# An encoder trunk with routed experts on one core: the scale and the 1/rms of the second norm moved out of x1's transposes into the router's weights and logits

## The chip, the cores and the metric

One core of one Trainium2 chip runs the whole kernel. The metric is the device time of one execution in microseconds, the median of three runs. Times inside the kernel come from one profiled execution and are counted from its first instruction.

## What is computed

A trunk of one layer over 512 tokens of 1024 columns, in fp32. The change lies between the first half of the layer, which ends with the sum x1, and the experts:

```
x1  = x + g1 * (y @ w_out)                                  # y: conv heads and spatial-gating heads
h2  = x1 / rms(x1) * norm2_g * (1 + sc2) + sh2              # sc2, sh2 from the conditioning vector
scores = sigmoid(h2 @ router_w)                             # 16 experts in 4 groups of 4
# the group with the highest sum of two (scores + router_b), in it the two highest experts;
# their weights are the two scores, divided by their sum
x2  = x1 + g2 * sum_e combine[:, e] * (silu(h2 @ w_gate[e]) * (h2 @ w_up[e])) @ w_down[e]
out = x2 / rms(x2) * final_g
```

## The kernel before, in words

Everything is written by hand: one program for each engine, semaphores between them, each engine strictly in the order written. P is 128, T = 4 token tiles, K = 8 column tiles, E = 16 experts. The big products take fp32 operands as two parts, hi and lo, and three products (`three`, lines 1326 to 1328). Weights come through a ring of 12 units of 1 MB, loaded on SP's queue; ScalarE writes the hi part of each half unit, a piece (`w_hi`, line 583), and GpSimd (up to piece 27) or VectorE (`low`, line 1040, two pieces at a time) the lo part. A unit is loaded again when TensorE has used its pieces (`piece_used`).

The stretch that matters here:

- `chunk(5)` and `chunk(6)` are the output projection's left and right 512 columns. `add_projection` (lines 921, 922) makes x1 in `xs`, the right half's four tiles as their banks get ready.
- ScalarE squares and roots each token tile (lines 674, 677). VectorE inverts, writes a diagonal of 1/rms (`scale_identity`, line 927), and TensorE multiplies x1's tiles by it (`turn_tile`, line 1421): a transpose that scales. Five of the eight column tiles are then scaled by 1 + sc2 and shifted on ScalarE (line 684), three on VectorE (line 952), into `h2T`.
- Ahead of its three, VectorE also scales the token rows (`scale_tokens`, line 933); GpSimd adds the shift (line 509) and stores them to `h2_dram` on its own queue.
- Eight products give the logits in four partial sums (line 1441); `lgT` is copied (line 959), folded (line 1445), and ScalarE takes the exponential (line 689). VectorE's router follows (lines 968 to 1013); TensorE counts ranks (lines 1452, 1455) after ten idle products that keep its clock up (line 1321); one-hots of places (line 1026) give the list of tokens of each expert (line 1462, `tok_of`, line 1031).
- GpSimd then gathers expert 0's and 1's rows from `h2_dram` into `x_rows`. VectorE splits four units of expert 0's weights (`low`, line 1040). TensorE turns expert 0's rows (`turn_rows`, line 1469); ScalarE and VectorE split them into `xT_hi` and `xT_lo` (lines 697, 1049); `in_proj(-1)` multiplies by gate and up weights.
- While expert 0 runs, VectorE computes the combine weights, one more `low` and the row numbers, and then `turned_low(3)`, expert 1's `xT_lo`. From there each step of the loop is one expert: its gate and up products, the expert before's down product, and the turn of the next one's rows.

## Time and profile before

| | us |
|---|---|
| median of three runs (568.99 to 570.47) | 569.04 |
| the profiled execution | 568.8 |
| its span, first to last instruction | 567.0 |
| TensorE busy | 524.4 (92%) |
| VectorE busy | 449.5 (79%) |
| ScalarE busy | 303.0 (53%) |
| GpSimd busy | 135.8 (24%) |

The span is 1.8 us shorter than the execution, which holds start and end besides. Busy shares are means over stages with different limits. For this change the stretch from about 205 to 275 us is to be read, and there the chain of waits: it names for every moment the engine that the end waited for.

### The profile page before, as it was taken

How to read it: one execution, taken by the hardware profiler on the slowest of the kernel's cores; microseconds unless marked ns; L12 is line 12 of the kernel's file. 1: busy time of each engine (PE TensorE's matmuls, PEld its weight loads, DVE VectorE, ACT ScalarE, POOL GpSimd, SP SyncE). 2: the span in 40 equal slices, each digit the busy share in tenths (PEclk: the TensorE clock that was granted, in tenths of full speed). 3: DMA queues.
4: the chain of work that ended last, by engine and by line, in shares of the span. 5: the costliest groups of instructions: out<-in, count | busy, mean ns of one | idle time of the engine just before them, and what ended most of it. 6: DMA issues, size and time to landing. Idle time of an engine off the chain costs nothing.

```text
span 567.0 us, 6891 instructions
## 1 busy us (share of the span) xinstructions
PE 524.4 (92%) x2418; PEld 408.9 (72%) x2419; DVE 449.5 (79%) x461; ACT 303.0 (53%) x376; POOL 135.8 (24%) x89
## 2 busy tenths in 40 slices
PE   1789999999969998869999999999999999999984
PEld 0258888887857875447788888888888888888741
DVE  1149996886846439696999999999999999999737
ACT  3156414131161026316877887778877788777513
POOL 0029963261263307250101111011110111000050
PEclk9999999999979999989999999999999999999998
DMA  8999729725994324128999999999999999991084
GB/s 336 410 394 412 285 75 355 306 82 184 407 418 137 120 75 149 75 93 311 328 385 392 396 411 422 407 407 409 408 419 423 422 398 403 422 400 72 37 311 173
DMA packets 35450, 171.11 MB, mean 302 GB/s; under 512 B 4362, under 2 KB 5458, under 8 KB 20068
## 3 DMA queue, kind: packets, MB, share of 16 engines
q1 hardware_dynamic: 27840, 151.04, 67.4%
q0 software_dynamic: 4032, 14.68, 6.8%
q10 hardware_dynamic: 3556, 5.09, 2.6%
q8 instruction: 14, 0.23, 0.2%
q14 instruction: 8, 0.07, 0.0%
HBM read 158.73 MB, written 12.08 MB: 301 GB/s over the span
## 4 chain that ended last, share of the span: by engine, by line
PE 82%; DVE 8%; DMA 5%; ACT 2%; POOL 1%; SPq 1%; issue 1%; ACTq 0%; DVEq 0%; POOLq 0%
PE bank L1326 24%; PE bank L1328 24%; PE bank L1327 24%; DMA ring<-in_w_ada 3%; PE bank L1469 2%; PE bank L1321 2%; DVE ring_lo L1040 2%; DVE h_tok L933 2%; DMA y_back<-y_dram,row_of 1%; PE bank L1495 1%; PE bank L1289 1%; PE bank L1372 1%; DVE out_sb L1228 1%; PE bank L1266 1%; POOL y_back L548 0%
## 5 line engine op out<-in xcount | busy, mean ns | idle before, releaser
L583 ACT ACTIVATE w_hi<-ring 128x1024 fp32r<-128x1024 f32 x220 | 218.5, 1059 | 55.7 <-DMA ring<-in_w_in 24.2
L1040 DVE TENSOR_TENSOR ring_lo<-ring,w_hi 128x2048 fp32r<-128x2048 f32 x96 | 215.5, 2286 | 12.9 <-ACT w_hi L583 12.9
L1326 PE MATMUL bank<-w_hi,xT_hi 128*128 128x512 f32 x256 | 102.6, 401 | 2.9 <-DVE xT_lo L1049 2.5
L475 POOL TENSOR_TENSOR ring_lo<-ring,w_hi 128x1024 fp32r<-128x1024 f32 x28 | 78.3, 2825 | 95.6 <-ACT w_hi L583 95.6
L1328 PE MATMUL bank<-ring_lo,xT_hi 128*128 128x512 f32 x256 | 100.9, 394 | 0.0
L1327 PE MATMUL bank<-w_hi,xT_lo 128*128 128x512 f32 x256 | 100.8, 394 | 0.0
L480 POOL COPY tok_now<-tok_of 128x1 int32 (+1 forms) x16 | 14.8, 926 | 194.0 <-PE bank L1469 180.9
L1326 PEld LDWEIGHTS bank<-w_hi,xT_hi 128*128 128x128 f32 x256 | 48.9, 191 | 13.4 <-DVE xT_lo L1049 3.0
L1328 PEld LDWEIGHTS bank<-ring_lo,xT_hi 128*128 128x128 f32 x256 | 48.6, 190 | 10.5
L1327 PEld LDWEIGHTS bank<-w_hi,xT_lo 128*128 128x128 f32 x256 | 48.7, 190 | 9.6
L1326 PE MATMUL bank<-w_hi,hT_hi 128*128 128x512 f32 x128 | 51.4, 401 | 4.6 <-POOL ring_lo L475 4.5
L1326 PE MATMUL bank<-w_hi,fT_hi 128*128 128x512 f32 x128 | 51.5, 403 | 0.0
L1327 PE MATMUL bank<-w_hi,hT_lo 128*128 128x512 f32 x128 | 50.7, 396 | 0.0
L1328 PE MATMUL bank<-ring_lo,hT_hi 128*128 128x512 f32 x128 | 50.6, 395 | 0.0
L1328 PE MATMUL bank<-ring_lo,fT_hi 128*128 128x512 f32 x128 | 50.0, 391 | 0.0
L1327 PE MATMUL bank<-w_hi,fT_lo 128*128 128x512 f32 x128 | 50.0, 391 | 0.0
L825 DVE SCALAR_TENSOR_TENSOR ring<-ring,vcols 128x2048 f32<-128x2048 f32 x14 | 43.3, 3095 | 6.3 <-DMA ring<-in_w_ada 5.2
L1326 PE MATMUL bank<-hT_hi,w_hi 128*128 128x512 f32 x96 | 37.7, 393 | 0.0
L1328 PE MATMUL bank<-hT_lo,w_hi 128*128 128x512 f32 x96 | 37.4, 390 | 0.0
L1327 PE MATMUL bank<-hT_hi,ring_lo 128*128 128x512 f32 x96 | 37.4, 390 | 0.0
L697 ACT ACTIVATE xT_hi<-bank 128x512 fp32r<-128x512 f32 x32 | 17.4, 596 | 32.9 <-PE bank L1469 32.9
L1326 PEld LDWEIGHTS bank<-w_hi,hT_hi 128*128 128x128 f32 x128 | 24.6, 192 | 12.3 <-issue 6.1
(222 smaller groups left out, 677.5 us busy)
## 6 DMA issues: line engine op xcount, KB each, us to landing
ring<-in_exp_w_gate SPq DMA_DIRECT2D x32, 1024.0 KB, 8.2
ring<-in_exp_w_up SPq DMA_DIRECT2D x32, 1024.0 KB, 7.5
ring<-in_exp_w_down SPq DMA_DIRECT2D x32, 1024.0 KB, 8.5
ring<-in_w_ada SPq DMA_DIRECT2D x24, 1024.0 KB, 14.4
ring<-in_w_in SPq DMA_DIRECT2D x10, 1024.0 KB, 18.3
y_dram<-y_rows SPq DMA_DIRECT2D x15, 512.0 KB, 8.9
ring<-in_w_out SPq DMA_DIRECT2D x4, 1024.0 KB, 11.9
xs<-in_x ACTq DMA_DIRECT2D x4, 512.0 KB, 6.6
```

Of the source, the lines that this page charges most:

```text
L475: nc.gpsimd.tensor_tensor(low_of_piece(p), raw_of(p), w_hi[:, p % SLOTS, :].bitcast(F32), ALU.subtract).then_inc(lo_pool, 1)
L480: nc.gpsimd.tensor_copy(tok_now[:, parity:parity + 1], tok_of[:, bass.ds(e, 1)]).then_inc(pool_step, 1)
L583: nc.scalar.activation(w_hi[:, p % SLOTS, :], raw_of(p), ACT.Copy).then_inc(hi_ready, 1)
L697: nc.scalar.activation(xT_hi[:, 4 * half:4 * half + 4, :], bank_k(4 + half), ACT.Copy).then_inc(s_xThi, 1)
L825: ins = v.scalar_tensor_tensor(out=unit, in0=unit, scalar=vcols[:, k:k + 1], in1=ring[:, ada_units[q][k - 1] % RING, :], op0=ALU.mult, op1 ...
L933: v.scalar_tensor_tensor(out=h2_tok[t // 2][:, t % 2, :], in0=xs[:, t, :], scalar=r2[:, t:t + 1], in1=scale2_b[:], op0=ALU.mult, op1=ALU.m ...
L1040: v.tensor_tensor(ring_lo[u][:], ring[:, u, :], w_hi[:, p % SLOTS:p % SLOTS + 2, :].bitcast(F32) .rearrange("p a n -> p (a n)"), ALU.subtr ...
L1321: mm(bank[:, b, :], ident[:], xs[:, 0, 0:BANK], start=True, stop=True)
L1326: mm(out_ap, a_hi, b_hi, start=first, stop=False)
L1327: mm(out_ap, a_lo, b_hi, start=False, stop=False)
L1328: return mm(out_ap, a_hi, b_lo, start=False, stop=last)
L1469: m = nc.tensor.transpose(bank[:, 4 + k // 4, (k % 4) * P:(k % 4 + 1) * P], x_rows[:, parity, :].rearrange("p (q k) -> p k q", k=K)[:, k, ...
```

## The change

x1 is transposed as it is (`turn_x1`, with the identity, in transpose mode), the left four column tiles before the statistics and before the right half is there. The scale 1 + sc2 goes into the router's weights `rw`, the shift into one sum per expert (`shift_sum`), and 1/rms on the logits of each token tile. The statistics are split: left squares during `chunk(6)`, right squares after. Token rows are made in three parts: left times scale on VectorE during `chunk(6)`, right times scale on GpSimd, and `finish_tokens` on VectorE (times 1/rms, plus shift) at three places of its queue: row 0 ahead of the copy of the logits, row 1 while TensorE counts ranks, rows 2 and 3 behind new one-hots of expert 0 (`onehot0`). SP stores them. Expert 0's rows are no longer gathered and turned: TensorE multiplies the finished token rows, which are still in SBUF, by `onehot0` (`pick_tokens`) and gets them turned. The gather starts with experts 1 and 2. On VectorE, the weight splits for expert 0 other than the first now come behind expert 0's `xT_lo`. The clock-keeping products are nine instead of ten, and the five ahead of the first turn are gone. SP also loads the router's bias, formerly on ScalarE's queue. The diff's core:

```diff
+                if u == FIRST_MOE_UNIT + RING - 1:
+                    sp.wait_ge(s_x1, 2 * T)
+                    sp.dma_start(rb_b[:], router_b.rearrange("(a e) -> a e", a=1).broadcast_to([P, E])).then_inc(rb_in, 16)
+                    for t in range(T):
+                        sp.wait_ge(s_h2b, H2_DONE[t])
+                        sp.dma_start(h2_dram[t * P:(t + 1) * P, :], h2_tok[t][:]).then_inc(s_h2st, 16)
...
+            for t in range(T):
+                pool.wait_ge(s_x1, T + t + 1)
+                if t == 2:
+                    pool.wait_ge(piece_used, FIRST_MOE_PIECE)
+                nc.gpsimd.tensor_tensor(h2_tok[t][:, BANK:D], xs[:, t, BANK:D], scale2_b[:, BANK:D],
+                                        ALU.mult).then_inc(s_h2a, 1)
...
-            for t in range(T):
-                pool.wait_ge(s_h2a, t + 1)
-                h2_t = h2_tok[t // 2][:, t % 2, :]
-                nc.gpsimd.tensor_tensor(h2_t, h2_t, shift2_b[:], ALU.add).then_inc(s_h2b, 1)
-                pool.wait_ge(s_h2b, t + 1)
-                pool.dma_start(h2_dram[t * P:(t + 1) * P, :], h2_t).then_inc(s_h2st, 16)
...
+            for e in (1, 2):
+                take(e, e % 2)
+            for e in (1, 2):
+                pool.wait_ge(pool_step, e + 1)
+                gather(e % 2)
...
+            for t in range(T):
+                act_e.wait_ge(s_x1, t + 1)
+                nc.scalar.activation(bank[:, 4 + t, :], xs[:, t, 0:BANK], ACT.Square,
+                                     accum_out=ss2_left[:, t:t + 1]).then_inc(s_sq2a, 1)
...
+                nc.scalar.activation(bank[:, b, :], xs[:, t, BANK:D], ACT.Square,
                                      accum_out=ss2[:, t:t + 1]).then_inc(s_sq2, 1)
                 act_e.wait_ge(s_sq2, t + 1)
-                nc.scalar.activation(ss2[:, t:t + 1], ss2[:, t:t + 1], ACT.Sqrt, bias=epsc,
+                nc.scalar.activation(ss2[:, t:t + 1], ss2[:, t:t + 1], ACT.Sqrt, bias=ss2_left[:, t:t + 1],
                                      scale=1.0 / D).then_inc(s_std2, 1)
...
+            for t in range(T - 1):
+                right_rms(t, t)
+            for k in (0, 1, 2, 3, 6):
+                act_e.wait_ge(s_x1T, k + 1)
+                nc.scalar.activation(x1T[:, k, :], bank[:, k_bank(k), :], ACT.Copy).then_inc(s_x1T_act, 1)
+            act_e.wait_ge(s_x1T_act, 5)
+            right_rms(T - 1, 7)
...
-            act_e.dma_start(rb_b[:], router_b.rearrange("(a e) -> a e", a=1).broadcast_to([P, E])).then_inc(rb_in, 16)
-            for n, k in enumerate(K2_ORDER[:5]):
-                act_e.wait_ge(s_x2T, n + 1)
-                nc.scalar.activation(h2T[:, k, :], bank[:, k, :], ACT.Identity, bias=mod2[:, k:k + 1],
-                                     scale=mod2[:, 8 + k:9 + k]).then_inc(s_h2T, 1)
...
+            high1(28)
+            act_e.wait_ge(s_logit, T)
+            nc.scalar.activation(rt(0), rt(26), ACT.Exp, scale=-1.0).then_inc(s_exp2, 1)
...
-            def scale_tokens(t):
-                dve.wait_ge(s_sq2, t + 1)
-                if t == 2:
-                    dve.wait_ge(piece_used, FIRST_MOE_PIECE)
-                v.scalar_tensor_tensor(out=h2_tok[t // 2][:, t % 2, :], in0=xs[:, t, :], scalar=r2[:, t:t + 1], in1=scale2_b[:],
-                                       op0=ALU.mult, op1=ALU.mult).then_inc(s_h2a, 1)
+            def scale_left(t):
+                to = h2_tok[t][:, 0:BANK] if t < 2 else left23[:, t - 2, :]
+                link(v.tensor_tensor(to, xs[:, t, 0:BANK], scale2_b[:, 0:BANK], ALU.mult))
...
+                for to, scaled, shift in parts:
+                    v.scalar_tensor_tensor(out=to, in0=scaled, scalar=r2[:, t:t + 1], in1=shift,
+                                           op0=ALU.mult, op1=ALU.add).then_inc(s_h2b, 1)
...
             for t in range(T):
+                scale_left(t)
...
+            v.tensor_tensor(rw[:, :, 0:E], rw[:, :, 0:E], columns_of(mod2[:, 8:16]), ALU.mult).then_inc(s_rws, 1)
+            for t in range(T):
                 add_projection(1, t)
-                if t >= 2:
-                    scale_identity(t - 2)
-            for t in (2, 3):
-                scale_identity(t)
-            for t in range(T):
-                scale_tokens(t)
-            for n in range(3):
-                k = K2_ORDER[5 + n]
-                dve.wait_ge(s_x2T, 5 + n + 1)
-                v.tensor_scalar(h2T[:, k, :], bank[:, k, :], mod2[:, 8 + k:9 + k], mod2[:, k:k + 1],
-                                ALU.mult, ALU.add).then_inc(s_h2T_dve, 1)
-
+            for k in (4, 5, 7):
+                dve.wait_ge(s_x1T, k + 1)
+                v.tensor_copy(x1T[:, k, :], bank[:, k_bank(k), :]).then_inc(s_x1T_dve, 1)
+            dve.wait_ge(s_std2, T - 1)
+            link(v.reciprocal(r2[:, 0:T - 1], ss2[:, 0:T - 1]))
+            finish_tokens(0)
...
+            for half in range(2):
+                dve.wait_ge(s_lgT, 1)
+                v.tensor_copy(lgT[:, 2 * half * P:2 * (half + 1) * P], bank[:, 4, 2 * half * P:2 * (half + 1) * P]).then_inc(s_lgTs, 1)
...
-            dve.wait_ge(s_lgT, 1)
-            v.tensor_copy(lgT[:], bank[:, 4, :]).then_inc(s_lgTs, 1)
+            for t in range(T):
+                dve.wait_ge(s_lg, t // 2 * 2 + 2)
+                v.scalar_tensor_tensor(out=routing[:, 26, t * E:(t + 1) * E], in0=bank[:, 1 + t // 2 * 2, t * E:(t + 1) * E],
+                                       scalar=r2[:, t:t + 1], in1=shift_logit, op0=ALU.mult, op1=ALU.add).then_inc(s_logit, 1)
...
+            finish_tokens(1)
             dve.wait_ge(s_rank, 1)
...
+            place0 = routing[:, 25, 8:8 + T]
...
+            for t in range(T):
+                v.tensor_scalar(onehot0[:, t, :], slot_iota[:], 1.0, place0[:, t:t + 1], ALU.add, ALU.is_equal).then_inc(s_oh0, 1)
+            for t in (2, 3):
+                finish_tokens(t)
...
-            dve.wait_ge(s_idx, 1)
-            v.tensor_copy(tok_of[:], bank[:, 3, 0:E]).then_inc(s_tok, 1)
...
-            for n in range(0, 8, 2):
-                low(FIRST_MOE_PIECE + n, FIRST_MOE_PIECE + n + 1)
...
+            low(FIRST_MOE_PIECE, FIRST_MOE_PIECE + 1)
+            turned_low_half(0, 1, picked(0))
+            dve.wait_ge(s_idx, 1)
+            v.tensor_copy(tok_of[:], bank[:, 3, 0:E]).then_inc(s_tok, 1)
+            turned_low_half(1, 2, picked(1))
+            link(v.scalar_tensor_tensor(out=rt(15), in0=bank[:, 2, 0:T * E], scalar=1.0, in1=mask16[:], op0=ALU.add, op1=ALU.mult))
+            link(v.tensor_scalar(rankm[:], rt(15), -1.0, None, ALU.add))
+            for n in range(2, 8, 2):
+                low(FIRST_MOE_PIECE + n, FIRST_MOE_PIECE + n + 1)
...
-            turned_low(1)
...
-            def turn_tile(t, ks):
-                for k in ks:
-                    m = mm(bank[:, k, t * P:(t + 1) * P], xs[:, t, k * P:(k + 1) * P], diag2[:, t, :], start=True, stop=True)
-                    if t == T - 1:
-                        m.then_inc(s_x2T, 1)
-
-
+            def turn_x1(k, t):
+                m = nc.tensor.transpose(bank[:, k_bank(k), t * P:(t + 1) * P], xs[:, t, k * P:(k + 1) * P], ident[:])
+                if t == T - 1:
+                    m.then_inc(s_x1T, 1)
+
+            pe.wait_ge(s_x1, T)
+            pe.wait_ge(s_sq2a, T)
+            for k in range(4):
+                for t in range(T):
+                    turn_x1(k, t)
+            pe.wait_ge(s_x1, 2 * T - 1)
+            pe.wait_ge(s_sq2, T - 1)
             for t in range(T - 1):
-                pe.wait_ge(s_diag2, t + 1)
-                turn_tile(t, range(4, 8))
+                for k in (4, 5, 6):
+                    turn_x1(k, t)
             pe.wait_ge(s_x1, 2 * T)
-            for t in range(T - 1):
-                turn_tile(t, range(0, 4))
-            pe.wait_ge(s_diag2, T)
-            turn_tile(T - 1, K2_ORDER)
-
-            pe.wait_ge(rw_in, 16)
-            for n, k in enumerate(K2_ORDER):
-                if n < 5:
-                    pe.wait_ge(s_h2T, n + 1)
-                else:
-                    pe.wait_ge(s_h2T_dve, n - 4)
-                m = mm(bank[32 * (k % 4):32 * (k % 4) + 32, 4, :], rw[:, k, :], h2T[:, k, :], start=(n < 4), stop=(n >= 4))
+            for k in (4, 5, 6):
+                turn_x1(k, T - 1)
+            for t in range(T):
+                turn_x1(7, t)
+
+            pe.wait_ge(s_rws, 1)
+            for k, kept, count in ((0, s_x1T_act, 1), (1, s_x1T_act, 2), (2, s_x1T_act, 3), (3, s_x1T_act, 4),
+                                   (4, s_x1T_dve, 1), (5, s_x1T_dve, 2), (6, s_x1T_act, 5), (7, s_x1T_dve, 3)):
+                pe.wait_ge(kept, count)
+                m = mm(bank[32 * (k % 4):32 * (k % 4) + 32, 4, :], rw[:, k, :], x1T[:, k, :], start=(k < 4), stop=(k >= 4))
             m.then_inc(s_lgT, 1)
-            pe.wait_ge(s_lgTs, 1)
-            for t in range(T):
-                m = mm(bank[:, 1, t * E:(t + 1) * E], lgT[:, t * P:(t + 1) * P], fold[:, 0:E], start=True, stop=True)
-            m.then_inc(s_lg, 1)
-
-            keep_clock_up(6, 10)
+            mm(bank[:, 6, 0:E], one_col.broadcast_to([P, P]), shift_sum[:], start=True, stop=True).then_inc(s_shift, 1)
+            for t in range(T):
+                pe.wait_ge(s_lgTs, t // 2 + 1)
+                mm(bank[:, 1 + t // 2 * 2, t * E:(t + 1) * E], lgT[:, t * P:(t + 1) * P], fold[:, 0:E], start=True, stop=True).then_inc(s_lg, 1)
+
+            keep_clock_up(5, 9)
             pe.wait_ge(s_mask, 1)
             for t in range(T):
                 for s in range(t + 1):
@@ -1454,6 +1523,23 @@
             for s in range(T):
                 m = mm(bank[:, 2, T * E:T * E + E], ones16[:], mask16[:, s * E:(s + 1) * E], start=(s == 0), stop=(s == T - 1))
             m.then_inc(s_rank, 1)
+
+            def pick_tokens(k, t, b, col):
+
+                return mm(bank[:, b, col:col + P], h2_tok[t][:].rearrange("p (q k) -> p k q", k=K)[:, k, :],
+                          onehot0[:, t, :], start=(t == 0), stop=(t == T - 1))
+
+
+            for t in range(T):
+                pe.wait_ge(s_oh0, t + 1)
+                pe.wait_ge(s_h2b, H2_DONE[t])
+                for k in range(4):
+                    m = pick_tokens(k, t, 4 + k, 0)
+            m.then_inc(s_xrTh, 1)
+            for k in range(4, K):
+                for t in range(T):
+                    m = pick_tokens(k, t, 1, (k - 4) * P)
+            m.then_inc(s_xrTh, 1)
 
             pe.wait_ge(s_tokval, 2)
             for n in range(2 * T):
@@ -1506,8 +1592,6 @@
                     m.then_inc(piece_used, 1)
 
 
-            keep_clock_up(6, 5)
-            turn_rows(0, 16)
             in_proj(-1, 0, range(0, 4), 0, 2)
             in_proj(-1, 0, range(4, 8), 1, 2)
             turn_rows(1, 16)
@@ -1521,7 +1605,7 @@
                 in_proj(h, i, range(4, 8), 2 * par + 1, tokens)
                 if turn:
                     pe.wait_ge(s_fTlo, i * 2 + (h + 1))
-                    turn_rows(h % 2, i * 16 + 32)
+                    turn_rows(h % 2, i * 16 + (16 + 16 * h))
                 else:
                     pe.wait_ge(s_fTlo, i * 2 + (h + 1))
                 if not (isinstance(i, int) and i == 0 and h == 0):
```

On TensorE, from the end of `chunk(6)` to the clock-keeping products, before (xs is x1, rw the router's weights, diag the diagonals):

```order
L1421 MATMUL bank<-diag_89,xs 128x128 [waits diag2_ready]
L1421 MATMUL bank<-diag_89,xs 128x128 x3
L1421 MATMUL bank<-diag_89,xs 128x128 [waits x1_ready]
L1421 MATMUL bank<-diag_89,xs 128x128 x11
L1421 MATMUL bank<-diag_89,xs 128x128 [waits diag2_ready]
L1421 MATMUL bank<-diag_89,xs 128x128 x7
L1441 MATMUL bank<-h2T,rw 32x512 [waits h2T_ready,router_w_in]
L1441 MATMUL bank<-h2T,rw 32x512 [waits h2T_ready] x4
L1441 MATMUL bank<-h2T,rw 32x512 [waits h2T_ready_dve] x3
L1445 MATMUL bank<-fold,lgT 128x16 [waits logits_kept]
L1321 MATMUL bank<-xs,ident 128x512 x10
```

and now:

```order
L1486 MATMUL bank<-ident,xs 128x128 [waits x1_left_squares,x1_ready]
L1486 MATMUL bank<-ident,xs 128x128 x15
L1486 MATMUL bank<-ident,xs 128x128 [waits x1_squares,x1_ready]
L1486 MATMUL bank<-ident,xs 128x128 x8
L1486 MATMUL bank<-ident,xs 128x128 [waits x1_ready]
L1486 MATMUL bank<-ident,xs 128x128 x6
L1510 MATMUL bank<-x1T,rw 32x512 [waits x1T_kept,router_scaled]
L1510 MATMUL bank<-x1T,rw 32x512 [waits x1T_kept] x3
L1510 MATMUL bank<-x1T,rw 32x512 [waits x1T_kept_dve] x2
L1515 MATMUL bank<-fold,lgT 128x16 [waits logits_kept] x4
L1387 MATMUL bank<-xs,ident 128x512 x9
```

The transposes no longer wait for a diagonal of VectorE; the first 16 wait for nothing of the right half, and the fold waits for halves of lgT.

On VectorE, from the token values (tok_val) to the split of expert 0's weights (ring_lo) and rows (xT_lo), before:

```order
L1013 TENSOR_TENSOR tok_val<-routing,tok_id 128x64 x2
L1021 TENSOR_TENSOR routing<-routing,bank 128x64 [waits rank_done]
L1021 TENSOR_TENSOR routing<-routing,bank 128x64
L1024 TENSOR_REDUCE routing<-routing 128x8 [waits expert_counts_kept]
L1026 TENSOR_SCALAR onehot<-slot_iota,routing 128x128 [waits dve_step]
L1026 TENSOR_SCALAR onehot<-slot_iota,routing 128x128 x7
L1031 CAST tok_of<-bank 128x16 [waits tokens_found]
L1040 TENSOR_TENSOR ring_lo_52<-ring,w_hi 128x2048 [waits hi_ready,dve_step]
L1040 TENSOR_TENSOR ring_lo_53<-ring,w_hi 128x2048 [waits hi_ready]
L1049 TENSOR_TENSOR xT_lo<-bank,xT_hi 128x512 [waits xT_hi_ready] x2
```

and now:

```order
L1063 TENSOR_TENSOR tok_val<-routing,tok_id 128x64 x2
L967 SCALAR_TENSOR_TENSOR h_tok_83<-h_tok_83,st,shift_b 128x1024 [waits h2_right_scaled]
L1070 SCALAR_TENSOR_TENSOR routing<-bank,mask_122 128x4 [waits rank_done]
L1074 TENSOR_SCALAR onehot_104<-slot_iota,routing 128x128 [waits dve_step]
L1074 TENSOR_SCALAR onehot_104<-slot_iota,routing 128x128 x3
L967 SCALAR_TENSOR_TENSOR h_tok_84<-left_86,st,shift_b 128x512 [waits h2_right_scaled]
L967 SCALAR_TENSOR_TENSOR h_tok_84<-h_tok_84,st,shift_b 128x512
L1082 TENSOR_TENSOR routing<-routing,bank 128x64 x2
L1095 TENSOR_TENSOR ring_lo_52<-ring,w_hi 128x2048 [waits hi_ready]
L1100 TENSOR_TENSOR xT_lo<-bank,xT_hi 128x512 [waits xT_hi_ready]
L1100 TENSOR_TENSOR xT_lo<-bank,xT_hi 128x512 [waits xT_hi_ready]
L1095 TENSOR_TENSOR ring_lo_53<-ring,w_hi 128x2048 [waits hi_ready,dve_step]
```

Token rows 1 to 3 (h_tok) and expert 0's one-hots have moved into this queue, three of the four weight splits behind expert 0's xT_lo.

## Rows read from the trace of the kernel before

**Rows 1.** The chain that ended last, 205 to 275 us: start us, us, what.

```profile
212.83 0.70 DVE xs L922
...
215.46 9.21 DVE h_tok L933 x4
224.66 0.73 DVE h2T L952
...
225.44 2.50 PE bank L1441 x6
...
228.03 0.70 DVE lgT L959
...
229.84 8.68 PE bank L1321 x20
...
242.14 8.89 DVE ring_lo L1040 x4
251.03 0.61 DVE xT_lo L1049
```

**Rows 2.** VectorE's timeline, 203 to 276: start, us, engine, line, operation, [idle before <-releaser].

```profile
207.71 0.70 DVE L921 TENSOR_TENSOR bank<-bank,g_b 128x512 f32<-128x512 f32 x1 [16.36 <-PE bank L1328]
...
230.13 0.20 DVE L968 TENSOR_SCALAR routing<-routing 128x64 f32<-128x64 f32 x1 [1.41 <-ACT routing L689]
...
237.19 0.35 DVE L1013 TENSOR_TENSOR tok_val<-routing,tok_id 128x64 f16<-128x64 f32 x2
238.89 0.35 DVE L1021 TENSOR_TENSOR routing<-routing,bank 128x64 f32<-128x64 f32 x2 [1.35 <-PE bank L1455]
...
239.60 1.66 DVE L1026 TENSOR_SCALAR onehot<-slot_iota,routing 128x128 f16<-128x128 f32 x8
...
241.54 0.17 DVE L1031 CAST tok_of<-bank 128x16 int32<-128x16 f32 x1 [0.21 <-PE bank L1462]
...
258.21 2.29 DVE L1040 TENSOR_TENSOR ring_lo<-ring,w_hi 128x2048 fp32r<-128x2048 f32 x1 [2.26 <-ACT w_hi L583]
...
266.33 1.29 DVE L1049 TENSOR_TENSOR xT_lo<-bank,xT_hi 128x512 fp32r<-128x512 f32 x2 [1.99 <-ACT xT_hi L697]
...
272.54 1.11 DVE L1146 TENSOR_SCALAR last_pick<-slot_iota,rankm,comb 128x128 f32<-128x128 f32 x4
```

**Rows 3.** Line 933 (token rows scaled): duration ns min/median/max, first and last start.

```profile
L933 DVE SCALAR_TENSOR_TENSOR h_tok<-xs,st,scale_b x4: 1276/2324/3517, 215.5 to 221.1; 128x1024 f32<-128x1024 f32 x4
```

**Rows 4.** Timeline of TensorE, 211 to 276 us.

```profile
211.26 0.39 PE L1328 MATMUL bank<-ring_lo,hT_hi 128*128 128x512 f32 x1
...
213.97 6.52 PE L1421 MATMUL bank<-diag,xs 128*128 128x128 f32 x56 [0.57 <-DVE diag L927]
...
248.92 1.23 PE L1469 MATMUL bank<-ident,x_rows 128*128 128x128 f32 x8 [3.02 <-DMA x_rows<-h_dram,tok_now]
251.69 0.80 PE L1326 MATMUL bank<-w_hi,xT_hi 128*128 128x512 f32 x1 [1.54 <-DVE xT_lo L1049]
...
265.07 1.04 PE L1469 MATMUL bank<-ident,x_rows 128*128 128x128 f32 x8
267.08 0.50 PE L1326 MATMUL bank<-w_hi,xT_hi 128*128 128x512 f32 x1 [0.97 <-DVE xT_lo L1049]
...
270.56 0.47 PE L1326 MATMUL bank<-w_hi,xT_hi 128*128 128x512 f32 x1 [0.43 <-DVE ring_lo L1040]
```

**Rows 5.** Timeline of ScalarE, 203 to 276 us.

```profile
249.67 1.11 ACT L697 ACTIVATE xT_hi<-bank 128x512 fp32r<-128x512 f32 x2 [14.85 <-PE bank L1469]
```

**Rows 6.** Timeline of GpSimd, 203 to 276 us.

```profile
221.20 2.37 POOL L509 TENSOR_TENSOR h_tok<-h_tok,shift_b 128x1024 f32<-128x1024 f32 x1
```

**Rows 7.** Busy time by stretch: five engines, granted clock, DMA share, GB/s.

```profile
249.90:256.70 6.80, 5.26 (x14) 3.96 (x13) 5.54 (x19) 1.94 (x3) 2.31 (x3) 0.50 0.28 95
161.10:167.90 6.80, 4.54 (x11) 3.62 (x12) 3.35 (x1) 4.99 (x6) 6.80 (x4) 0.50 1.02 424
297.25:315.00 17.75, 17.75 (x86) 14.89 (x86) 17.43 (x14) 13.88 (x16) 2.38 (x2) 1.00 1.01 399
```

More of the change, by code:

```diff
@@ L104, in trunk_kernel @@
     shift2_b = at("shift2_b", A_AT + 4 * KB, [P, D], F32)
[L105 removed]
+    h2_tok = [at(f"h2_tok{t}", base, [P, D], F32) for t, base in
+              enumerate((B_AT, B_AT + 4 * KB, HT_AT + 24 * KB, HT_AT + 28 * KB))]
+    left23 = at("left23", S_AT, [P, 2, BANK], F32)
     wsT = at("wsT", S_AT, [P, H, P], F32)
@@ L258, in bank_k, with picked, k_bank @@
             return bank[:, b, :].rearrange("p (k n) -> p k n", n=P)
+        def picked(half):
+            return bank[:, 4:8, 0:P] if half == 0 else bank_k(1)
+        def k_bank(k):
+            return (k + 4) % 8
         row_f, over_f, place_f = routing[:, 23, 0:2 * T], routing[:, 24, :], routing[:, 25, 0:2 * T]
@@ L686, in _ @@
-            for p in range(28, 31):
-                high1(p)
-            act_e.wait_ge(s_lg, 1)
-            nc.scalar.activation(rt(0), bank[:, 1, 0:T * E], ACT.Exp, scale=-1.0).then_inc(s_exp2, 1)
-            for p in range(31, 36):
+            for t in range(T - 1):
[3 more added lines that the diff above has]
+                nc.scalar.activation(x1T[:, k, :], bank[:, k_bank(k), :], ACT.Copy).then_inc(s_x1T_act, 1)
@@ L691, in _ @@
+            act_e.wait_ge(s_x1T_act, 5)
+            right_rms(T - 1, 7)
+            nc.scalar.activation(rsp[:, 0:1], epsc, ACT.Exp)
+            high1(28)
+            act_e.wait_ge(s_logit, T)
+            nc.scalar.activation(rt(0), rt(26), ACT.Exp, scale=-1.0).then_inc(s_exp2, 1)
+            for p in range(29, 36):
                 high1(p)
@@ L941, in _ @@
             for t in range(T):
[L942 to L953 removed]
+                scale_left(t)
+            dve.wait_ge(rw_in, 16)
+            dve.wait_ge(s_mod2, 2)
+            link(v.tensor_tensor(rw_shift[:], rw[:, :, 0:E], columns_of(mod2[:, 0:8]), ALU.mult))
+            link(v.tensor_reduce(shift_sum[:], rw_shift[:].rearrange("p k e -> p e k"), AX.X, ALU.add))
+            v.tensor_tensor(rw[:, :, 0:E], rw[:, :, 0:E], columns_of(mod2[:, 8:16]), ALU.mult).then_inc(s_rws, 1)
+            for t in range(T):
+                add_projection(1, t)
+            for k in (4, 5, 7):
[4 more added lines that the diff above has]
+            finish_tokens(0)
+            for half in range(2):
+                dve.wait_ge(s_lgT, 1)
+                v.tensor_copy(lgT[:, 2 * half * P:2 * (half + 1) * P], bank[:, 4, 2 * half * P:2 * (half + 1) * P]).then_inc(s_lgTs, 1)
+            dve.wait_ge(s_shift, 1)
+            shift_logit = rw_shift[:, 0, :]
+            link(v.tensor_copy(shift_logit, bank[:, 6, 0:E]))
+            dve.wait_ge(s_std2, T)
+            link(v.reciprocal(r2[:, T - 1:T], ss2[:, T - 1:T]))
             dve.wait_ge(s_late, 4)
```

79 lines of the change are left out of this document (42 added, 37 removed).

## The prediction

> **What bounds the kernel now.** I read the chain of waits first. From the end of the output projection to the first product of expert 0 it leaves TensorE: the last sum of x1 ends at 213.53, then VectorE scales token rows for 9.21 us ahead of its three columns of h2T, and logits, clock-keeping and the router's small steps follow [rows 1]. TensorE starts expert 0 at 251.69, 40 us after its last projection product at 211.26 + 0.39 [rows 4]. From expert 1 on, TensorE is the bound: in one step of 17.75 us it is busy for 17.75, VectorE for 17.43 [rows 7], and the only later gap that the chain shows is the 0.43 us at 270.56 [rows 4]. So what the change gains or loses up to about 270 stays to the end.
>
> The second view is VectorE's timeline. Its first step of the router is at 230.13, and the first half of expert 1's xT_lo at 266.33 [rows 2]. Between the two it does not stop for long: 1.35 for the ranks, 0.21 for the token list, 2.26 and 1.99 for ScalarE. The four weight splits of 8.89 us lie just where expert 0's tokens are gathered [rows 1], so the 3.02 us that TensorE waited for that gather [rows 4] was mostly hidden: x_rows arrived at 248.92, VectorE was free at 251.03 [rows 1].
>
> **The change part by part**, against the profiled execution of 568.8 us (span 567.0), which is 0.24 under the median of the runs, 569.04.
>
> *x1.* VectorE's four sums of the right half no longer have reciprocals and diagonals between them. The last bank is ready at 211.65 [rows 4]; the two sums take 0.62 + 0.70 [rows 1], so x1 ends at about 213.1 instead of 213.53. Left squares, left products and the router's scaled weights run ahead of that, under the second half of the projection, where VectorE sits idle for 16.36 us [rows 2] and ScalarE for longer. GpSimd's four right products are half of its 1024-column row of 2.37 [rows 6], 1.2 each, done by 214.5.
>
> *x1 to the router.* 32 raw transposes replace 32 products with a diagonal, which were 64 instructions, since a plain fp32 product is two (56 in 6.52, 0.116 each [rows 4]). Eight raw transposes are eight instructions in 1.04 [rows 4], so 32 take 3.7 and, because the left ones need no statistics, run from 211.5 to 215.2. VectorE copies three columns at 0.70 each (the price of its lgT copy [rows 1]) from 214.5 to 216.5; ScalarE's five at 0.55 (two in 1.11 [rows 5]) end before. From the last copy to lgT lay 1.2: three logit products took 2.50 [rows 1], one alone is between 0.83 and 2.50, and I take 1.2 since its neighbours run beside earlier copies. That gives 217.7. Meanwhile VectorE finishes token row 0. Such an instruction takes 1.28 undisturbed and up to 3.52 while GpSimd works [rows 3]; GpSimd is idle then, so 1.28, to 217.9. From the lgT copy's start to the router's first step lay 2.1 (228.03 to 230.13 [rows 1, 2]); after it there are the same copy in halves, four small scalings and three small steps more, but they overlap the fold products: 2.1, at most 3.0. The router starts at 220.0 instead of 230.13: 10.1 earlier, between 9 and 11.
>
> Here a rule speaks against the change. The rows show eight transposes between products at full clock and none alone for long [rows 4]. By the Trainium skill (TensorE: Matmul & The Clock Gate, Part 4: PE-mode transpose) a transpose does not count as TensorE work as a product does, so 32 in a row could let the clock fall. By the rows of the diagonal products the sum stands as above; by the rule it is the first rival below.
>
> *Router to expert 1 on VectorE.* The router's 7.4 us (230.13 to 237.54 [rows 2]) are unchanged, to 227.4. From there to expert 1's first xT_lo lay 28.8 us (237.54 to 266.33 [rows 2]), of which 5.8 were the four waits: 23.0 of work. The change puts into the same queue token row 1 (1.28), four fp32 one-hots (1.11, as the last expert's picks [rows 2]), rows 2 and 3 in four halves (2.6, half of 1.28 each) and 0.2 for the places: 5.2. Of the waits, the ranks' is covered by token row 1: 18 instead of 20 clock-keeping instructions at 0.434 start 1.8 after the lgT copy (228.03 to 229.84 [rows 1]), at 219.7, and end at 227.5; the mask is there before, the ranks at 228.2, and VectorE asks at 228.6. ScalarE's two go, as its inputs now come some 10 us before VectorE asks. 28.2 us, so expert 1's xT_lo starts at 255.6 instead of 266.33: **10.7 earlier**. The token rows are then not in waits but in the queue that sets the end, and of expert 0's earlier start only the exchange 5.8 for 5.2 is left.
>
> *TensorE.* The picks are 32 plain products, 64 instructions at 0.116: 3.7 for the first half, held by token row 3 at 232.4, so to 233.4, and 3.7 for the second, to 237.1, then the token list's 8 small products. VectorE's queue reaches xT_lo at about 237.0, so expert 0 starts near 238, with one wait of 0.9 for the second weight split, which now lies behind it. 48 products at 0.227 are 10.9 (before, 13.4 from 251.69 to 265.07, with the clock at half until 256.7 [rows 4, 7]). It ends near 250, the transposes of expert 1 (1.04) by 251, and TensorE stands still until 256.3. The gather that these need starts after the token list at 238 and needs 7.4 (241.54 to 248.92 [rows 2, 4]), so it is there at 245.5. The stores of the token rows, now on SP's queue ahead of weight unit 50, end by about 236, and unit 50 has to wait for TensorE's second piece, near 240, anyway; they cost nothing unless they came 4 us later.
>
> *Clock.* Twice in the profile TensorE stood or nearly stood for some us and the granted clock was 0.50 (1.2 GHz instead of 2.4) for 6.8 us [rows 7]; after the gather it was at work for 5.0 of these. A wait of 5 us ahead of expert 1 should do the same. At half, the first 12 products take 4.9 us instead of 2.9; before, the next one waited for its weight split until 3.5 after the start anyway (267.08 to 270.56 [rows 4]). Cost 1.4, between 0 (no fall) and 2.8 (all 6.8 us).
>
> **Sum.** -10.7 + 1.4 = -9.3: 559.5 for the profiled execution, 559.7 for the median. A measurement of this kernel tells 0.3% (1.7 us) from no change.
>
> **Rivals.**
> (1) The clock falls already in the router. At the transposes it costs one logit product and the fold at half rate, about 1.4, and clock-keeping then ends near 230, so that the ranks are 0.5 late: 561.6. At the picks, where TensorE waits for VectorE up to four times, the second half takes 3.7 more and VectorE stops for the token list: 563.4. For: gaps like the 3.02 ahead of x_rows went with a fall [rows 4, 7]; against: the gaps here are about 1 us. The Trainium skill's rule on transposes gives the first of the two times.
> (2) The stretch from x1 to the router shrinks by less. VectorE's two-input steps wait for GpSimd's (1.28 became 3.52 [rows 3]); if the right products run late, token row 0 and behind it lgT come up to 2.3 later, and if copies and scalings take the upper prices 1.5 more: 563.5.
> (3) VectorE's queue is not what expert 1 waits for. Then TensorE goes on at about 251.5, 15.6 earlier than 267.08, with no fall of the clock: 553.4. Against: it needs some 5 us less VectorE work than the rows add up to.
> (4) Slower. The clock falls at the transposes and stays at half through clock-keeping and picks. Transposes, logits and fold are 5 us later, the 18 clock-keeping instructions take 15.6, so the ranks come at 241.0 where VectorE asks at 228.6 in the forecast, 12.4 later; the picks' second half adds 3.7. -9.3 + 16.1 is 6.8 over the kernel before: 575.8. It turns slower by 1.7 only if the half clock lasts some 20 us; the two falls in the trace lasted 6.8 [rows 7].
>
> **Chances.** Forecast 0.67 (its own range 558.2 to 561.3: clock 0 to 2.8, router 9 to 11), (1) 0.14, (2) 0.10, (3) 0.05, (4) 0.04. The range for 8 in 10 runs from 557.0 to 563.8: it takes in the forecast and most of (1) and (2). Faster by more than 1.7: 0.93; between, where (2) and (1) add up with more half clock: 0.03; slower: 0.04.
>
> **What would show it.** Right: the router's first step on VectorE near 220; expert 0's first product near 238; expert 1's near 256 behind an idle of about 5 us that ends with VectorE's xT_lo, the clock at 0.50 around it; VectorE without an idle of over 0.5 from the mask to there. Steps of 17.75 us afterwards. Wrong: clock at 0.50 between 212 and 237; VectorE waiting for ranks or token list; expert 1 starting right behind its transposes; or later steps longer than 17.75, which would mean that the queue of VectorE never catches up.

## The result, and the profile after

| | before | changed |
|---|---|---|
| median of 12 runs, us | 569.31 (566.80 to 570.47) | 567.77 (566.46 to 568.81) |
| the profiled execution, us | 568.8 | 567.32 |
| its span, us | 567.0 | 565.3 |

The ratio is 0.9969, with a 95% interval of 0.9957 to 0.9982: faster by 1.5 us, where 9.3 were forecast. The range given, 557.0 to 563.8, does not hold the time.

First TensorE's timeline in the changed kernel (start, us, line, operation, count, and in brackets the idle time before it with what ended it):

```profile
211.97 3.66 PE L1486 MATMUL bank<-ident,xs 128*128 128x128 f32 x32
...
229.54 15.54 PE L1529 MATMUL bank<-onehot,h_tok 128*128 128x128 f32 x64 [1.35 <-DVE onehot L1074]
244.92 0.35 PE L1548 MATMUL bank<-tok_val,onehot 128*128 128x16 f16 x8
...
249.27 0.47 PE L1392 MATMUL bank<-w_hi,xT_hi 128*128 128x512 f32 x1 [1.17 <-DVE ring_lo L1095]
...
257.56 1.04 PE L1555 MATMUL bank<-ident,x_rows 128*128 128x128 f32 x8
264.05 0.80 PE L1392 MATMUL bank<-w_hi,xT_hi 128*128 128x512 f32 x1 [5.45 <-DVE xT_lo L1100]
...
277.54 1.04 PE L1555 MATMUL bank<-ident,x_rows 128*128 128x128 f32 x8
```

The 32 raw transposes (L1486) stand where the 64 instructions of the diagonal products stood [rows 4] and take 3.66 us. The picks (L1529) are the long row: 64 instructions in 15.54 us, where 7.4 were forecast. The eight products of the token list (L1548) stand behind them. Expert 1's first product starts at 264.05, behind an idle of 5.45 that VectorE's xT_lo ends; before it was at 267.08 [rows 4]. The next transposes come at 277.54 instead of 279.33: of the 3.0 us at expert 1's start 1.8 are left there, about what the span gained (1.7).

VectorE's timeline, from the router's first step to expert 1's xT_lo:

```profile
220.49 0.20 DVE L1018 TENSOR_SCALAR routing<-routing 128x64 f32<-128x64 f32 x1 [0.32 <-ACT routing L716]
...
227.81 1.28 DVE L967 SCALAR_TENSOR_TENSOR h_tok<-h_tok,st,shift_b 128x1024 f32<-128x1024 f32 x1
229.01 0.16 DVE L1070 SCALAR_TENSOR_TENSOR routing<-bank,mask 128x4 f32<-128x4 f32 x1
229.20 0.88 DVE L1074 TENSOR_SCALAR onehot<-slot_iota,routing 128x128 f32<-128x128 f32 x4
...
231.98 0.75 DVE L967 SCALAR_TENSOR_TENSOR h_tok<-h_tok,st,shift_b 128x512 f32<-128x512 f32 x1
...
235.00 2.27 DVE L1095 TENSOR_TENSOR ring_lo<-ring,w_hi 128x2048 fp32r<-128x2048 f32 x1
238.12 0.69 DVE L1100 TENSOR_TENSOR xT_lo<-bank,xT_hi 128x512 fp32r<-128x512 f32 x1 [0.85 <-ACT xT_hi L736]
245.31 0.17 DVE L1110 CAST tok_of<-bank 128x16 int32<-128x16 f32 x1 [6.49 <-PE bank L1548]
245.75 0.69 DVE L1100 TENSOR_TENSOR xT_lo<-bank,xT_hi 128x512 fp32r<-128x512 f32 x1 [0.27 <-ACT xT_hi L736]
...
246.83 6.70 DVE L1095 TENSOR_TENSOR ring_lo<-ring,w_hi 128x2048 fp32r<-128x2048 f32 x3
...
257.28 2.29 DVE L1095 TENSOR_TENSOR ring_lo<-ring,w_hi 128x2048 fp32r<-128x2048 f32 x1
...
263.33 1.27 DVE L1100 TENSOR_TENSOR xT_lo<-bank,xT_hi 128x512 fp32r<-128x512 f32 x2
```

The router starts at 220.49 instead of 230.13 [rows 2]: 9.6 earlier. Expert 1's xT_lo starts at 263.33 instead of 266.33: only 3.0 are left of that. On the way three waits of 0.85, 6.49 and 0.27, together 7.6 us, have a bracket. The big one is ahead of tok_of (L1110), VectorE's copy of the token list, which stands between the two halves of expert 0's xT_lo; the list of VectorE's queue under "The change" leaves that step out. TensorE makes the token list (L1548) behind all 64 pick instructions. The three weight splits of 6.70 us that VectorE could have done meanwhile stand behind the wait.

Busy time by stretch of the changed kernel: length, five engines with their counts, granted clock, DMA share, GB/s:

```profile
211.90:215.70 3.80, 3.80 (x37) 3.56 (x39) 2.35 (x5) 3.45 (x9) 3.58 (x7) 1.00 0.66 213
230.76:234.17 3.41, 3.41 (x15) 3.41 (x16) 3.34 (x11) 0.00 (x0) 0.00 (x0) 0.51 0.71 279
238.70:245.00 6.30, 6.30 (x31) 6.29 (x30) 0.11 (x1) 0.00 (x0) 0.00 (x0) 1.00 0.00 0
261.50:268.30 6.80, 4.25 (x10) 3.39 (x11) 6.47 (x15) 2.62 (x3) 0.00 (x0) 0.50 0.48 193
297.25:315.00 17.75, 17.75 (x86) 14.88 (x85) 16.89 (x13) 13.88 (x17) 1.88 (x3) 1.00 1.00 398
```

The clock is at 1.00 through the transposes and through most of the picks' second half (238.70 to 245.00), where TensorE is busy without a gap and still slow. So half clock is not what makes the picks long, nor are the stores of the token rows: the DMA share there is 0.00. It is at 0.50 around expert 1's start, as forecast, and the steps afterwards take the 17.75 us of before [rows 7].

What is slow shows in the weight loads (LDWEIGHTS) that go ahead of the products (one line of the kernel each: min, median and max in ns, first and last start). The last line is from the kernel before, its products with a diagonal:

```profile
L1529 PEld LDWEIGHTS bank<-onehot,h_tok x64: 313/336/340, 229.5 to 244.6; 128*128 128x128 f32 x64
...
L1486 PEld LDWEIGHTS bank<-ident,xs x32: 138/140/143, 211.7 to 215.2; 128*128 128x128 f32 x32
...
L1555 PEld LDWEIGHTS bank<-ident,x_rows x120: 185/188/191, 257.3 to 509.0; 128*128 128x128 f32 x120
...
L1421 PEld LDWEIGHTS bank<-diag,xs x64: 186/192/193, 212.2 to 220.1; 128*128 128x128 f32 x64
```

A pick's stationary operand, the one that the weight load reads, is the token row at every eighth fp32 column, 32 bytes apart (`h_tok` as `(q k)`, column k). Its load takes 0.336 us. The diagonal products are plain fp32 products too, of the same shape, and their operand lay in neighbouring columns: 0.192 us a load. From start to start the 64 pick instructions take 0.24 us each (229.5 to 244.7), twice the 0.116 of the diagonal products.

### The profile page after: what moved, and what is told of

The parts are those of the page before. It is cut to its first block, busy times and chain, and to the rows that moved or that the text cites. A ratio compares the mean times of both kernels' runs of the same rounds, so it can differ in the third digit from the quotient of the medians.

```text
span 565.3 us, 6952 instructions
## 1 busy us (share of the span) xinstructions
PE 524.4 (93%) x2432; PEld 416.7 (74%) x2433; DVE 448.8 (79%) x475; ACT 304.2 (54%) x385; POOL 123.8 (22%) x83
## 4 chain that ended last, share of the span: by engine, by line
PE 82%; DVE 8%; DMA 5%; ACT 2%; issue 1%; POOL 1%; SPq 1%; ACTq 0%; DVEq 0%; POOLq 0%
PE bank L1392 24%; PE bank L1394 24%; PE bank L1393 24%; DMA ring<-in_w_ada 4%; PE bank L1529 3%; PE bank L1555 2%; DVE ring_lo L1095 2%; DMA y_back<-y_dram,row_of 1%; PE bank L1581 1%; PE bank L1355 1%; PE bank L1438 1%; DVE out_sb L1294 1%; PE bank L1332 1%; PE bank L1486 1%; POOL y_back L566 0%
## 5 line engine op out<-in xcount | busy, mean ns | idle before, releaser
L501 POOL COPY tok_now<-tok_of 128x1 int32 (+1 forms) x15 | 12.9, 861 | 212.4 <-PE bank L1555 180.5
L1394 PEld LDWEIGHTS bank<-ring_lo,hT_hi 128*128 128x128 f32 x128 | 24.7, 193 | 5.3
```

Source lines behind the costliest of these rows:

```text
L501: nc.gpsimd.tensor_copy(tok_now[:, parity:parity + 1], tok_of[:, bass.ds(e, 1)]).then_inc(pool_step, 1)
L1394: return mm(out_ap, a_hi, b_lo, start=False, stop=last)
```

## The experiments

None of the kernels below leaves out a part of the computation. The ratios are to runs of the kernel before that were taken beside them, with medians of 569.31 (the first three experiments and every fourth column) and 570.01 (the others). My theory: the picks are slow because of the distance of the columns that they read, and the missing 8 us are VectorE's wait behind them. The rival: the picks are slow for another reason, or the time goes elsewhere, so that neighbouring columns or another order of the same work change little. The last runs ask what bounds the stretch once the wait is gone.

**Neighbouring columns.** The order of the 1024 columns among the eight column tiles is free for expert 0, if its gate and up weights are loaded in the same order. So each pick reads 128 neighbouring columns, and the weight rows come as eight blocks:

```diff
-                return mm(bank[:, b, col:col + P], h2_tok[t][:].rearrange("p (q k) -> p k q", k=K)[:, k, :],
+                return mm(bank[:, b, col:col + P], h2_tok[t][:].rearrange("p (b q j) -> p b j q", q=P, j=1)[:, k // 1, k % 1, :],
...
-                    load(u, rows_of(w, e)[:, 4 * (n % 2):4 * (n % 2) + 4, :], 4)
+                    if u < 42:
+                        h0 = 4 * (n % 2)
+                        rows0 = w[0, e].rearrange("(b p j) n -> p b j n", p=P, j=1)
...
+                            load(u, rows0[:, h0:h0 + 4, 0, :], 4)
```

> Expert 0's gate and up weights are loaded in another row order, so that each pick product reads 128 neighbouring columns of the token rows instead of every eighth; nothing else differs from the changed kernel. Theory A (the stationary operand read with a stride of eight columns is what slows the picks): the weight load of a pick falls from 0.336 us to about 0.19, the 64 instructions from 15.5 us to between 7.4 and 8, VectorE's wait for the token list from 6.5 us to under 1, expert 1's first xT_lo comes near 256, and the time falls by 6 to 7.5 us, to about 561. Theory B (the picks are slow for another reason: the granted clock of 0.50 near 231 us, the token rows' stores that read the same rows, the accumulation over tiles): the load stays near 0.34, the picks at 15 us, the time within 1 us of the changed kernel's 567.8.

Measured: 559.68 us (558.61 to 560.47), ratio 0.9813 (0.9762 to 0.9865). TensorE's timeline, and the loads of its picks:

```profile
229.80 3.13 PE L1540 MATMUL bank<-onehot,h_tok 128*128 128x128 f32 x24 [1.34 <-DVE onehot L1085]
233.13 4.70 PE L1540 MATMUL bank<-onehot,h_tok 128*128 128x128 f32 x40 [0.20 <-DVE h_tok L978]
...
238.18 0.50 PE L1403 MATMUL bank<-w_hi,xT_hi 128*128 128x512 f32 x1 [0.17 <-DVE xT_lo L1111]
...
242.02 0.47 PE L1403 MATMUL bank<-w_hi,xT_hi 128*128 128x512 f32 x1 [0.85 <-DVE ring_lo L1106]
...
250.28 1.04 PE L1566 MATMUL bank<-ident,x_rows 128*128 128x128 f32 x8
256.81 0.80 PE L1403 MATMUL bank<-w_hi,xT_hi 128*128 128x512 f32 x1 [5.50 <-DVE xT_lo L1111]
```

```profile
L1540 PEld LDWEIGHTS bank<-onehot,h_tok x64: 186/192/193, 229.8 to 237.4; 128*128 128x128 f32 x64
```

With 0.192 us a load the picks end at 237.8 instead of 245.1, VectorE does not stop for the token list, and expert 1 starts at 256.81, 7.2 earlier than in the changed kernel. The gain is a little over the expected one, and the time is the one that was forecast for the change itself (559.7), with the wait for token row 3 (0.20), the wait of 0.85 inside expert 0 and the idle of 5.50 ahead of expert 1 in their places. The picks' price is the missing term. That the time agrees to 0.1 is luck: in this profile the fall of the clock at expert 1 cost 0.65 (12.90 us from its first product to the next transposes, against 12.25 in the kernel before), where 1.4 were forecast.

**The token list first.** The picks stay strided. Only the order is changed: the list's products ahead of the picks' second half on TensorE, and three splits ahead of xT_lo's second half on VectorE.

```diff
-            turned_low_half(1, 2, picked(1))
...
             for n in range(2, 8, 2):
                 low(FIRST_MOE_PIECE + n, FIRST_MOE_PIECE + n + 1)
+            turned_low_half(1, 2, picked(1))
...
-            for k in range(4, K):
-                for t in range(T):
-                    m = pick_tokens(k, t, 1, (k - 4) * P)
-            m.then_inc(s_xrTh, 1)
-
             pe.wait_ge(s_tokval, 2)
...
             m.then_inc(s_idx, 1)
+            for k in range(4, K):
+                for t in range(T):
+                    m = pick_tokens(k, t, 1, (k - 4) * P)
+            m.then_inc(s_xrTh, 1)
```

> The picks stay as they are; on TensorE the eight products of the token list go ahead of the second half of the picks, and on VectorE the three weight splits go ahead of the second half of expert 0's xT_lo. Theory A (what costs time is that VectorE, whose queue sets expert 1's start, stands still for 7.6 us behind the picks): its wait for the token list goes, about 6.7 us of splits fall into the time of the picks, expert 1's first xT_lo comes near 257 instead of 263.3 and the time falls by 5 to 6.5 us, to 561 to 563, with picks as slow as now (15.5 us). Theory C (the time hangs on expert 0's own start, which the picks set): expert 0 still starts its second half behind the picks near 246, and the time stays within 1 us of 567.8.

Measured: 559.89 us (558.83 to 560.23), ratio 0.9811 (0.9760 to 0.9862). VectorE's timeline, and TensorE's at expert 1:

```profile
238.18 0.69 DVE L1100 TENSOR_TENSOR xT_lo<-bank,xT_hi 128x512 fp32r<-128x512 f32 x1 [0.85 <-ACT xT_hi L736]
...
239.37 6.69 DVE L1095 TENSOR_TENSOR ring_lo<-ring,w_hi 128x2048 fp32r<-128x2048 f32 x3
246.10 0.69 DVE L1100 TENSOR_TENSOR xT_lo<-bank,xT_hi 128x512 fp32r<-128x512 f32 x1
...
257.45 1.29 DVE L1100 TENSOR_TENSOR xT_lo<-bank,xT_hi 128x512 fp32r<-128x512 f32 x2 [0.79 <-ACT xT_hi L724]
```

```profile
256.19 1.04 PE L1555 MATMUL bank<-ident,x_rows 128*128 128x128 f32 x8
...
258.20 0.50 PE L1392 MATMUL bank<-w_hi,xT_hi 128*128 128x512 f32 x1 [0.97 <-DVE xT_lo L1100]
```

The picks are as slow as in the change (their loads have a median of 336 ns), yet the time is that of neighbouring columns. The 6.69 us of splits lie where the wait of 6.49 was. So what the slow picks cost in the changed kernel is what VectorE loses behind them. They are not free as work of TensorE: here expert 1 starts right behind its transposes, so TensorE is the bound, and the 15.5 us of picks lie in its path. As there is no idle of 5 us ahead of expert 1, the clock stays at 1.00 there, and the gain is 1 to 3 us over the expected one. So this order comes to the same time as neighbouring columns by another path.

**Without the picks.** Logits, statistics and token rows stay as changed; expert 0's rows are gathered and turned as before.

```diff
-            low(FIRST_MOE_PIECE, FIRST_MOE_PIECE + 1)
-            turned_low_half(0, 1, picked(0))
...
-            for n in range(2, 8, 2):
+            for n in range(0, 8, 2):
                 low(FIRST_MOE_PIECE + n, FIRST_MOE_PIECE + n + 1)
+            turned_low(1)
...
+            keep_clock_up(6, 5)
+            turn_rows(0, 16)
```

> Only the part with the logits and the token rows is kept; expert 0's rows are gathered and turned as in the kernel before, with its four splits ahead of xT_lo. Theory A (the router's earlier start is worth its 10 us, the picks give most of it away): router near 220.5, token list near 234.5, gathered rows about 7.4 us later at 242, expert 0's first product near 244.6, at half clock for about 5 us, expert 1's first xT_lo near 259, and a time near 562, 7 us under the kernel before. Theory C (the earlier start of expert 0 by picks is where the little gain comes from): without picks the time is not better than the changed kernel's 567.8, or as long as the kernel before, 569.3.

Measured: 560.97 us (560.64 to 564.47), ratio 0.9851 (0.9797 to 0.9905). VectorE's timeline:

```profile
234.99 8.90 DVE L1092 TENSOR_TENSOR ring_lo<-ring,w_hi 128x2048 fp32r<-128x2048 f32 x4
243.81 1.28 DVE L1097 TENSOR_TENSOR xT_lo<-bank,xT_hi 128x512 fp32r<-128x512 f32 x2
...
258.27 1.29 DVE L1097 TENSOR_TENSOR xT_lo<-bank,xT_hi 128x512 fp32r<-128x512 f32 x2 [1.95 <-ACT xT_hi L729]
```

The four splits lie over the gather as before, and xT_lo follows without a wait. The part around the logits alone is worth 569.31 - 560.97 = 8.3 us. The picks as written give 6.8 of that back (567.77). With neighbouring columns they add 1.3 (559.68): that is under the 1.7 us that a measurement tells from no change, though each of the six runs there lies below each of the six here.

**Half and a quarter of the distance.** The same edit as in the first experiment with `j=4` (every fourth column, 16 bytes apart) and `j=2` (8 bytes).

> As the dense version, but each pick reads every fourth column of the token rows (a stride of 16 bytes), with expert 0's weights in the row order that belongs to it. Under theory A, if any stride costs the whole price: weight load near 0.336, picks near 15.5 us, time near 567.8. If the price grows with the stride: load between 0.19 and 0.336, picks 8 to 15 us, time in proportion between 561 and 567.8. Under theory B as now, 567.8.

> As the dense version with a stride of two columns (8 bytes). If any stride costs the whole price (load 0.336 us at a stride of eight, 0.330 at four): load near 0.33, picks near 15 us, time near 567. If the price grows with the stride: load between 0.19 and 0.33 and a time between 560 and 567.

Measured: 566.81 us (566.14 to 567.88), ratio 0.9944 (0.9912 to 0.9976), for every fourth; 560.40 us (558.93 to 561.69), ratio 0.9828 (0.9793 to 0.9863), for every second. The loads of their picks, every fourth column and then every second:

```profile
L1540 PEld LDWEIGHTS bank<-onehot,h_tok x64: 309/330/331, 229.3 to 243.9; 128*128 128x128 f32 x64
```

```profile
L1540 PEld LDWEIGHTS bank<-onehot,h_tok x64: 194/197/332, 230.1 to 239.0; 128*128 128x128 f32 x64
```

The price is not proportional to the distance: 0.197 at 2 columns, 0.330 at 4, 0.336 at 8. It jumps between 2 and 4. The loads of 0.33 at every second column are among the 18 that start from 230.8 to 234.3, where the granted clock was 0.50. The kernel with every fourth column loads expert 0's weights in another order too and is about as slow as the change, so that order by itself is not what the first experiment gained by.

**Both repairs together.** Neighbouring columns and the token list first.

> Dense picks and, besides, the token list ahead of the picks' second half with three splits ahead of xT_lo's second half. Theory A (both single changes remove the same wait of VectorE): the gains do not add up; VectorE has under 1 us of waits left to fill in the dense version, so 559 to 560. Theory C (each removes a wait of its own on TensorE): some 553.

Measured: 560.36 us (559.38 to 561.12), ratio 0.9830 (0.9803 to 0.9858): no better than either alone, and close to the 559 to 560 expected. They repair the same wait, and the second now has a price: TensorE stands for 4.06 us behind the first 12 products of expert 0, because xT_lo's second half lies behind the three splits. Expert 1 starts at 258.41, right behind its transposes; with neighbouring columns alone it was 256.81, behind the idle of 5.50.

**The small steps later.** Neighbouring columns; and the combine weights, row numbers and overflow counts, 7.7 us of VectorE's queue ahead of expert 1's xT_lo, and the last picks, which stood behind it, are spread over later experts' steps of VectorE's program.

```diff
-            for n in range(2):
-                weights_of_choice(n)
-            normalise()
-            weights_of_experts()
-            rows_of_places()
             low(moe_piece(0, 0), moe_piece(0, 0) + 1)
...
             turned_low(3)
...
             dve_step_of(0, 0, keep=False)
+            for n in range(2):
+                weights_of_choice(n)
             dve_step_of(0, 1, stored=False)
+            normalise()
+            weights_of_experts()
             dve_step_of(1, 0, stored=False)
+            rows_of_places()
```

> Dense picks; the combine weights, row numbers and overflow counts (about 7.8 us of small VectorE steps ahead of expert 1's xT_lo) and the last expert's picks go in pieces of 0.5 to 2 us between later expert steps. Theory A (VectorE's queue, not TensorE, sets expert 1's start in the dense version, where TensorE stands still for 5.5 us): expert 1's first xT_lo comes at about 251.5 instead of 256, its products start at full clock, and the time falls by 4 to 6.5 us, to 553 to 556; VectorE's idle in later steps (about 10 us in all) takes up the pieces. Theory D (VectorE has no room later: 17.4 of 17.75 us in a step are work): the pieces come back as waits of TensorE in those steps, and the time stays between 558 and 560.

Measured: 554.94 us (553.13 to 555.33), ratio 0.9739 (0.9713 to 0.9764), the best of all. TensorE's timeline:

```profile
249.18 1.04 PE L1569 MATMUL bank<-ident,x_rows 128*128 128x128 f32 x8
251.19 0.50 PE L1406 MATMUL bank<-w_hi,xT_hi 128*128 128x512 f32 x1 [0.97 <-DVE xT_lo L1111]
...
254.67 0.47 PE L1406 MATMUL bank<-w_hi,xT_hi 128*128 128x512 f32 x1 [0.43 <-DVE ring_lo L1106]
...
263.44 1.04 PE L1569 MATMUL bank<-ident,x_rows 128*128 128x128 f32 x8
```

Expert 1 follows its transposes at once. With neighbouring columns VectorE's queue was what set its start. From its first product to the next transposes it takes 12.25 us here, as in the kernel before (267.08 to 279.33), and 13.49 in the changed kernel (264.05 to 277.54), where the clock was at half: that fall cost 1.2. The profiled execution is the fastest of its five (553.13) and shows no fall of the clock between 210 and 290 us.

**All three.** The last kernel with the token list first as well.

> As the version before it, with the token list and the three splits ahead as well. VectorE is then no longer what expert 1 waits for, so Theory A: within 1 us of that version, since TensorE starts expert 0 no earlier; the splits ahead remove the 0.85 us that expert 0's third product group waits for, at most.

Measured: 560.93 us (559.87 to 561.77), ratio 0.9839 (0.9811 to 0.9867): 6.0 over the kernel without that order. TensorE's timeline, and VectorE's xT_lo of expert 1:

```profile
235.02 3.82 PE L1543 MATMUL bank<-onehot,h_tok 128*128 128x128 f32 x32
...
245.64 0.79 PE L1406 MATMUL bank<-w_hi,xT_hi 128*128 128x512 f32 x1 [4.05 <-DVE xT_lo L1111]
...
256.26 1.04 PE L1569 MATMUL bank<-ident,x_rows 128*128 128x128 f32 x8
258.28 0.50 PE L1406 MATMUL bank<-w_hi,xT_hi 128*128 128x512 f32 x1 [0.97 <-DVE xT_lo L1111]
```

```profile
257.53 1.29 DVE L1111 TENSOR_TENSOR xT_lo<-bank,xT_hi 128x512 fp32r<-128x512 f32 x2 [9.75 <-ACT xT_hi L735]
```

That is not what was expected. VectorE now stands for 9.75 us ahead of expert 1's xT_lo: with its small steps gone TensorE is the bound, and what TensorE loses stays. In the two profiles, 7.7 us apart, expert 1 starts 7.1 later (258.28 for 251.19). From expert 0's first product to its third piece of weights lie 7.0 us instead of 3.8, because of the wait of 4.05 for xT_lo (0.82 there, for a weight split); from there to the transposes 10.6 instead of 8.3, with 12 products at a granted clock of 0.50 (243.80 to 250.60). That makes 5.6 of the order. The other 1.5 lie ahead of expert 0, where the clock was at 0.51 in the picks (230.00 to 233.40), and in the other profile it was not; whether that comes of the order is not shown. So the order that saves 8 us behind slow picks costs some 6 behind quick ones, once VectorE's queue no longer sets expert 1's start.

## Why the prediction was wrong

**What held.** The transposes took 3.66 for 3.7, and the router began at 220.49 for 220.0, on an execution whose last projection product was already some 0.5 later than that of before. Token row 1 covered the ranks: the step that needs them (L1070) has no bracket. VectorE was through its first split at 237.3, for 237.0, and its work from the router to expert 1's xT_lo was 27.8 us, for 28.2. Expert 1 waited 5.45 for VectorE with the clock at half, for an idle of about 5, and that fall cost 1.2, for 1.4. The later steps stayed at 17.75.

**What failed** is one term: "The picks are 32 plain products, 64 instructions at 0.116: 3.7 for the first half [...] and 3.7 for the second, to 237.1." They took 0.24 each and ended at 245.1, 8 us later. The 0.116 came from the diagonal products, which have the same shape but read neighbouring columns; I did not look at the picks' stride. The old trace held a sign of it: the transposes of gathered rows read every eighth column too, and their loads take 0.188, where those of another transpose with neighbouring columns take 0.140 (L1388). But from start to start both take 0.11 an instruction, so no row there gave the price for a product. A term without its own row should have had an upper bound from above the dense one, and had none.

The second step falls with it: "28.2 us, so expert 1's xT_lo starts at 255.6". From the router's end at 227.9 VectorE took 27.8 of work and 7.6 of waits, to 263.33. -9.3 + 7.6 is -1.7, against the -1.5 measured. Neighbouring columns take the wait away and give the forecast's own path, with expert 1's xT_lo at 256.08 behind VectorE's queue, so the cause is shown and not only a sum that fits. The list first takes the wait away too; that it comes to the same time is in part chance, since TensorE is the bound there and the clock does not fall.

The loads took 0.197 us at a step of 2 columns, 0.330 at 4 and 0.336 at 8. The Trainium skill (SBUF — State Buffer, Door 1: The DMA port swizzle) says that SBUF is read in lines of 16 bytes, and that full bandwidth needs at least two accesses to a line. fp32 columns at a step of 2 meet each line twice, at 4 and 8 once, and the loads jump just there. The same passage of the Trainium skill names 4 fp32 as a step that is free; here a step of 4 was not, and the measurement decides. That the lines are the reason no run shows; the runs show the jump.

**The rivals.** Rival (1) had two halves. At the transposes and up to the picks the clock stayed at 1.00, so the first did not happen. By the Trainium skill (TensorE: Matmul & The Clock Gate, Part 4: PE-mode transpose) a transpose does not count as TensorE work as a product does; 32 of them in 3.66 us, between products, brought no fall here, and a longer row was not tried. The other half named the right symptom (VectorE stops for the token list) for the wrong reason: a fall in the picks came, 230.76 to 234.17, but most of the second half ran at 1.00 and was as slow. Rival (2) did not happen: token row 0 and the copies of lgT came without a wait for GpSimd. Rival (3), that expert 1 follows its transposes at about 251.5, is what the small steps moved later bring about (251.19), and the picks in neighbouring columns with them: VectorE's work did not shrink by itself, 7.7 us of it had to be moved. Rival (4) did not happen.

## What to carry to other kernels

Before a duration is taken from a row of the same shape, compare the strides of its operands as well, the stationary one's above all; where they differ, the term needs a bound of its own. A slow stretch on one engine costs what queues behind its last result on the others: first see what could stand ahead of that wait, and see again once the stretch is quick: the order that saved 8 us here behind the slow picks cost some 6 behind the quick ones, once VectorE's small steps were out of the way. If an engine's queue sets when the next big piece starts, small work that is needed only at the end is worth moving past it: here it brought another 4.7 us (559.68 to 554.94).
